# A sixth pair of split-weight rows in a streaming-encoder layer, with the queries stored in the third gate row

**Profiler page.** One profiled execution on the slowest core, in us unless ns is written; L12 is line 12 of the kernel. 1 busy time (PEld: TensorE's weight loads), 2 busy tenths in 40 slices (PEclk: granted clock), 3 DMA queues, 4 the chain that ended last, 5 costly groups with the idle time before them and its releaser, 6 DMA issues.

```text
span 564.2 us, 7222 instructions; the slowest of 8 cores (558.7 to 564.2 us)
## 1 busy us (share of the span) xinstructions
PE 519.7 (92%) x2788; PEld 428.7 (76%) x2788; DVE 400.7 (71%) x453; ACT 289.1 (51%) x385; POOL 152.8 (27%) x61
## 2 busy tenths in 40 slices
PE   0979969999999997999999999998978889999995
PEld 0857648888889887987888887766857668888884
DVE  2277888677976848537766545478797899998773
ACT  4443344524412323546435457376855687776662
POOL 0000331371913305403112013020000046555551
PEclk9979999999999997999999999999989898888887
DMA  8996723663744636237676027176789869999941
GB/s 243 329 334 218 245 90 91 248 186 110 240 142 146 214 118 186 76 112 256 229 258 174 16 83 229 62 227 226 256 263 332 299 224 277 310 311 325 339 153 38
DMA packets 32290, 115.86 MB, mean 205 GB/s; under 512 B 3584, under 2 KB 4224, under 8 KB 32128
## 3 DMA queue, kind: packets, MB, share of 16 engines
q1 hardware_dynamic: 31248, 112.00, 60.5%
q10 hardware_dynamic: 1008, 3.41, 1.8%
HBM read 114.87 MB, written 0.52 MB: 205 GB/s over the span
## 4 chain that ended last, share of the span: by engine, by line
PE 72%; DVE 16%; ACT 4%; DMA 3%; issue 2%; POOL 1%; SPq 1%; ACTq 0%; DVEq 0%
PE acc L439 24%; PE acc L420 24%; PE acc L770 8%; DVE w_lo L1299 6%; PE st L527 2%; DMA area<-x_t 2%; DVE ring L1343 2%; PE st L463 1%; PE st L803 1%; PE acc L631 1%; DVE ring L1346 1%; ACT w_hi L932 1%; PE acc L483 1%; DMA ring<-ada_pieces 1%; DVE area L1409 1%
## 5 line engine op out<-in xcount | busy, mean ns | idle before, releaser
L387 POOL TENSOR_TENSOR w_lo<-raw,w_hi 128x1024 fp32r<-128x1024 f32 x45 | 120.1, 2679 | 374.6 <-ACT w_hi L932 374.6
L932 ACT ACTIVATE w_hi<-raw 128x1024 fp32r<-128x1024 f32 x100 | 104.2, 1057 | 43.7 <-PE acc L439 16.8
L439 PE MATMUL acc<-w_hi,h_hi 128*128 128x512 f32 x256 | 108.9, 425 | 7.1 <-DVE gates L1672 2.3
L1299 DVE TENSOR_TENSOR w_lo<-raw,w_hi 128x1024 fp32r<-128x1024 f32 x55 | 86.9, 1600 | 30.9 <-ACT w_hi L932 30.5
L439 PE MATMUL acc<-w_hi,h_lo 128*128 128x512 f32 x256 | 105.7, 413 | 0.0
L439 PE MATMUL acc<-w_lo,h_hi 128*128 128x512 f32 x256 | 105.6, 412 | 0.0
L420 PE MATMUL acc<-h_hi,w_hi 128*128 128x512 f32 (+1 forms) x240 | 77.0, 397 | 4.2 <-DVE area L1409 3.1
L420 PE MATMUL acc<-h_hi,w_lo 128*128 128x512 f32 (+1 forms) x240 | 74.7, 387 | 0.0
L420 PE MATMUL acc<-h_lo,w_hi 128*128 128x512 f32 (+1 forms) x240 | 74.5, 387 | 0.0
L439 PEld LDWEIGHTS acc<-w_hi,h_hi 128*128 128x128 f32 x256 | 52.0, 203 | 21.4 <-issue 5.8
L439 PEld LDWEIGHTS acc<-w_hi,h_lo 128*128 128x128 f32 x256 | 52.0, 203 | 11.0
(11 more groups left out here) (288 smaller groups left out, 746.2 us busy)
## 6 DMA issues: line engine op xcount, KB each, us to landing
raw<-w_stream SPq DMA_DIRECT2D x100, 512.0 KB, 5.8
ring<-ada_pieces SPq DMA_DIRECT2D x32, 512.0 KB, 6.3
area<-w_stream SPq DMA_DIRECT2D x30, 512.0 KB, 7.0
maps<-w_stream SPq DMA_DIRECT2D x16, 512.0 KB, 7.0
area<-x_t SPq DMA_DIRECT2D x8, 512.0 KB, 9.5
ring<-mix_pieces SPq DMA_DIRECT2D x8, 512.0 KB, 14.1
swb<-w_stream SPq DMA_DIRECT2D x8, 512.0 KB, 6.6
gates<-mix_pieces SPq DMA_DIRECT2D x4, 512.0 KB, 15.0
```

What stands on the lines that cost most here:

```text
L387: pool.tensor_tensor(w_lo[:, n % SPLIT], raw_unit(n), w_hi[:, n % SPLIT].bitcast(F32), ALU.subtract).then_inc(S["lo_pool"], 1)
L439: mm = pe.matmul(result(name)[:, 0:HALF], tile_of(x, k), wt[:, n % SPLIT, w], start=i == 0 and kk == 0 and t == 0, stop=n == units[-1] and ...
L932: act.activation(w_hi[:, n % SPLIT], raw_unit(n), ACT.Copy).then_inc(S["hi_ready"], 1)
L1299: tt(w_lo[:, n % SPLIT], raw_unit(n), w_hi[:, n % SPLIT].bitcast(F32), ALU.subtract).then_inc(S["lo_dve"], 1)
```

**Starting point.**

| | before |
|---|---|
| time, median of 3 runs | 566.32 us (565.1 to 582.6) |
| span of the profiled execution, core 2 | 564.2 us (cores: 558.7 to 564.2) |
| PE busy | 519.7 us (92%) |
| DVE busy | 400.7 us (71%) |
| ACT busy | 289.1 us (51%) |
| POOL busy | 152.8 us (27%) |
| DMA | 115.86 MB, mean 205 GB/s |

**Task.**

```python
h = rms_norm(x, norm_mix_g) * (1.0 + scale_mix) + shift_mix
(da_q, da_k, da_v, sw_q, sw_k, sw_v, ssm_z, ssm_xbc, ssm_dt, gate_logits) = _split(h @ w_in, IN_SPLITS)
o_a = differential_attention(da_q, da_k, da_v, lam, da_subln_g, lam_init)
o_b = sliding_window_attention(sw_q, sw_k, sw_v, sw_sinks)
o_c = mamba2_ssd(ssm_z, ssm_xbc, ssm_dt, conv_w, conv_b, dt_bias, A_log, D, norm_g)
g_a, g_b, g_c = split(sigmoid(gate_logits), 3)
merged = g_a * (o_a @ w_a) + g_b * (o_b @ w_b) + g_c * (o_c @ w_c)
x = x + gate_mix * (merged @ w_out)
h = rms_norm(x, norm_mlp_g) * (1.0 + scale_mlp) + shift_mlp
x = x + gate_mlp * (square(relu(h @ w_mlp1)) @ w_mlp2)
return rms_norm(x, final_norm_g)
```

**Patch.** SPLIT, the number of pairs of rows for the high and low halves, becomes 6 instead of 5. This adds 8 KB in each partition. The queries lose their own tile of 2 KB and use the first half of the third gate row, which is a scratch row in the first norm and takes the gate of branch a after the scores. All loops that look ahead by SPLIT units look ahead by one more.

```diff
-SPLIT = 5
+SPLIT = 6
...
-        qda = sb("qda", [P, DA_HEADS * P])
...
+        qda = gates[:, 2, 0:DA_HEADS * P]
...
-            take("swq", qda[:], HALF, ACT.Copy)
+            take("swq", qda, HALF, ACT.Copy)
...
-            take("turn_q", qda[:], HALF, ACT.Copy)
+            take("turn_q", qda, HALF, ACT.Copy)
```

**Outcome.** New time over old: 1.009, so slower.

The change makes the kernel slower: 570.55 us (median of 17 runs) against 565.1 us for the kernel before (17 runs beside it), ratio 1.009 with a 95% interval of 1.0071 to 1.0108. That is 5.4 us, less than 2%, but clear of noise.

What follows compares the result with a forecast made beforehand. The prediction took TensorE to bound the kernel nearly everywhere, its work unchanged by the sixth pair. Gains of 1.2 us and perhaps 0.8 us gave 566.3 - 2.0 = 564.3 us, range 560.0 to 568.5 us.

Steps and rivals of the forecast that it cites:

- the sum: Whole kernel: 566.3 - 2.0 = 564.3 us, with a chance of 0.93 for within 2%.
- one more only fills earlier: Last long stretch, 513 to 557 us: the pairs are full there, so a sixth only fills earlier; no gain counted.
- The branch stage gains 1.2 us, and perhaps 0.8 us more.: 402 to 447 us, where pairs run dry: one conversion and load made ahead, once, worth 2.35 / 2 = 1.2 us, perhaps 0.8 more.
- The further 0.8 us: After 385 us: perhaps 0.8 us out of 4.4 us in which weight loads and matmuls waited for halves.
- In the last stretch TensorE bounds the kernel, at a granted clock of 0.81.: 513 to 557 us: TensorE busy 44.00 of 44.00 us, ScalarE waiting on it for 27.5 us in all.
- Moving the queries costs nothing.: Queries in the third gate row: no cost, as that row is written only after the last score.
- ScalarE and VectorE prepare one unit more before each result is taken, 572.7 us.: 417 to 447 us, loads the limit: some four jobs each wait 1.6 us more, 566.3 + 6.4; slower by over 2%: 0.04.

**Why the prediction was wrong.**

The prediction was 564.3 us, a gain of 2.0 us, with a range of 560.0 to 568.5; the change cost 5.4 us and the time is 570.55 us.

**The main cause, which the sum did not have.** This is the step that failed. The prediction took the filling of one more pair as free ("one more only fills earlier"). It is not: it is one more rounding on ScalarE and one more subtraction on GpSimd, in one burst, at 69 to 78 us. The third subtraction in a row meets a VectorE step with two inputs in SBUF, and that step takes 2.77 us instead of 0.75. TensorE comes 2.0 us later to the dt sums (on core 0 it waits 3.67 us instead of 1.63), and its clock is at 0.50 for longer after the wait, which costs 1.6 us more. Together the way from the dt product at 69 us to the running sums at 98 us is 32.1 us instead of 28.5 in the median of the cores, so 3.6 of the 5.4 us are here. Three kernels show it. With the sixth pair left unused in the first jobs the time was 567.5 us (ratio 1.0026), and the step took 0.75 us. With five pairs and one useless GpSimd subtraction at that place it was 569.9 us (ratio 1.0086), and the step took 2.75 us. With six pairs and only the third subtraction moved by a few microseconds the stretch was 27.9 us, and the mean core at an undisturbed clock took 1.9 us more than before, where the whole change costs it 4.6 us. The rows for this were in the trace of before: the modulation sums took 0.75 us alone, and 2.38 to 2.76 us beside GpSimd's subtractions at 62 to 75 us.

**"The branch stage gains 1.2 us, and perhaps 0.8 us more."** The branch stage, 402 to 447 us, gained nothing: TensorE is idle for 6.7 us in these 45 us before and after. VectorE is as busy there as before, 14.57 of the first 15 us. What failed here is the step that one conversion made ahead relieves it. VectorE's program has the distance built in: as the program reads, with six pairs there are as many conversions between two gated products as with five, and the chain has the same 2.35 us for two of them. The further 0.8 us were to come from shorter waits for halves, and these waits did get shorter: in the last stretch 8.2 to 8.6 us with five pairs and the queries moved, 1.3 to 2.3 us after the change. What was missing is the other side, the 3.5 to 6.8 us of new waits for results, told further below.

**"In the last stretch TensorE bounds the kernel, at a granted clock of 0.81."** TensorE was full there because its clock was low. After the change the same stretch is at 1.00, TensorE is busy for 40.74 of 44 us and VectorE for 41.41, and the stretch from 466 us to the end takes 94.4 us against 95.3 (medians of the cores). The low clock belonged to the one profiled execution of the kernel before (0.94 on average over its cores, against 0.98 in the median of 31 others). The full clock is not the work of the sixth pair: with five pairs and only the queries moved the windows on core 0 show the same, VectorE full and TensorE not:

```profile
466.00:514.00 48.00, 42.66 (x195) 33.68 (x194) 48.00 (x33) 36.48 (x42) 27.57 (x10) 1.00 0.97 303
```

VectorE and GpSimd set nearly the same pace there as TensorE at 0.81. The last stretch of this kernel takes 94.1 us. The forecast of no gain in this stretch held, its reason did not. The Trainium skill, page "TensorE: Matmul & The Clock Gate", section "Seeing it yourself", names a peak-current limiter at 13/16 of the clock, that is 0.8125; the 0.81 on all eight cores of the profile before, from 465 us on, agrees with it. What set it off in this profile and not in the others no run shows.

**"Moving the queries costs nothing."** With the queries moved alone the kernel took 567.1 us, ratio 1.0026 (1.0003 to 1.0049). It is not the main cause, but a cost of up to 0.5% can't be ruled out.

**"ScalarE and VectorE prepare one unit more before each result is taken, 572.7 us."** This was the prediction's own way to come out slower. The side was right, and such waits exist, but they are smaller and elsewhere than it had them. It had the loads in 417 to 447 us as the limit, four times 1.6 us, and TensorE's idle time in that stage did not grow. What TensorE does wait for is VectorE, which by its program has one more low half ahead of each result (no run takes this order away alone): 0.9 us for the gates near 415 us, on every core with six pairs, against 0.1 us with five, and 3.5 to 6.8 us for the squares in the MLP, against none. The second is paid back by the shorter waits for halves in the same stretch. With the sixth pair left unused in the first jobs the kernel took 2.3 us more than before (up to 3.4 us by the interval), which bounds what all this can cost.

**What is left, 1.8 us of the 5.4, is explained in part.** Near 220 us TensorE waits 4.3 us for VectorE on every core of the five kernels with six pairs, and 3.4 us on every core of the three with five: a low half on VectorE ahead of that result takes 2.95 us instead of 2.03, again beside GpSimd. Core 0, before and then after:

```profile
211.45 2.03 DVE L1299 TENSOR_TENSOR w_lo<-raw,w_hi 128x1024 fp32r<-128x1024 f32 x1
```

```profile
214.60 2.95 DVE L1299 TENSOR_TENSOR w_lo<-raw,w_hi 128x1024 fp32r<-128x1024 f32 x1
```

Then there is the wait for the gates. From the running sums to the up projection at 466 us TensorE needs 369.5 to 371.5 us in three profiles with six pairs and 368.2 to 368.7 us in three with five (medians of the cores). So about 1 us or more is lost late with the sixth pair itself. How the rest divides between this, the move of the queries and the spread of the slowest of eight cores no run tells.

**What to carry to other kernels.**

A deeper buffer changes when its producers work. Before adding a slot, find the burst in which it is first filled, and ask which engine shares a port with the producer and what that engine has to do at that moment. Steps of VectorE with two inputs in SBUF ran 2 us longer beside a GpSimd subtraction and those that read PSUM did not, so a helper on GpSimd belongs beside the latter. And a larger distance puts one more conversion ahead of every result that the converting engine also has to take: in the MLP the sixth pair saved TensorE 6 to 7 us of waits for halves and cost it 3.5 to 6.8 us of waits for results. Last, compare the granted clock of a stretch with that of other executions before a wait is read from one profile.

**What was not expected of the hardware.**

One VectorE step that took 2.0 us longer cost TensorE 3.6 us. The other 1.6 us is the clock of TensorE: on core 0, after 3.67 us of idleness, it was at 0.50 (1.2 GHz) from 84 to 88 us and at 0.84 on average from 88 to 92 us. With the gap filled by 18 matmuls the clock was 1.00 from the dt sums to the running sums on all eight cores, and this work took 14.5 us instead of 17.7. That this shortens the whole kernel is not shown: with 28 matmuls in the gap it took 570.38 us.

A lower clock need not be a slower kernel. The last 95 us ran at 0.81 in one profile and at 0.96 to 1.00 in others, and took 95.3 against 94.1 us (five pairs, queries moved): TensorE gained idle time and little else, since VectorE was busy for 48.00 of 48 us.
